# Far tokens' first norm: second half's variance by GpSimd sums and one matmul, first variance ahead of the projection tiles

## What was changed

- The second half's eight squares get places of their own (`sqb`, which lies over `ghb` and `glb`). GpSimd adds them into the first with seven additions, and one matmul (`second_var`) takes the mean. It stands after the first half's key matmuls of block 4.
- The first half's eight variance matmuls and the second half's mean matmul now stand before projection tile `pb` 3 and no longer between `pb` 3 and `pb` 4. The second mean goes to bank 0 and doesn't wait for the first half's centring.
- The low part of key tile 0 is made by GpSimd, no longer by VectorE.
- ScalarE makes all first-half squares before the high parts of the key tiles; its second `rstd` stands after the first half's high part of block 5.
- VectorE centres the second half at once, then makes the low part of key tile 1, and takes `pb` 3 after it. The low part of key tile 2 is made before `finish(1)`; it was made after it.

```diff
--- before.py
+++ after.py
@@ -203,7 +203,7 @@
 
 def low_by(n):
 
-    if n < 3 or n >= PLACE["kb", 0]:
+    if n < 3 or n > PLACE["kb", 0]:
         return "dve"
     if CONV_FIRST <= n < CONV_END:
         return "pool" if STREAM[n][0] == "db" or STREAM[n - 1][0] == "db" else "dve"
@@ -267,7 +267,7 @@
     "w_rest0", "w_rest1", "w_high", "w_low_pool", "w_low_dve", "w_used",
     "silu_done", "prod_done", "prod_hi", "prod_lo", "down_out", "acc_a", "acc_b",
     "a_sum", "a_mean", "a_cent", "a_sq", "a_sqsum", "a_var", "a_log", "a_rstd", "a_scaled", "a_x1_hi", "a_x1_lo",
-    "b_sum", "b_mean", "b_cent", "b_sq", "b_sqsum", "b_log", "b_rstd", "b_scaled", "b_x1_hi", "b_x1_lo",
+    "b_sum", "b_mean", "b_cent", "b_sq", "b_sqadd", "b_sqsum", "b_log", "b_rstd", "b_scaled", "b_x1_hi", "b_x1_lo",
     "x1_own", "x1_moved", "ka_kept", "kb_out", "kb_kept",
     "own_kept", "conv_sig", "glu_done", "tap_done", "tail_saved", "q_set", "gate_done",
     "va_out", "va_kept", "vb_out", "vb_kept",
@@ -340,6 +340,8 @@
         with ExitStack() as c:
             ghb, glb = sb("ghb", [P, 3, TB], F32R, c), sb("glb", [P, 3, TB], F32R, c)
             tmb = sb("tmb", [P, 4, TB], F32, c)
+        with ExitStack() as c:
+            sqb = sb("sqb", [P, KB, CH], F32, c)
         with ExitStack() as c:
             vb_all = sb("vb_all", [P, FAR, D], F32, c)
             lsq = sb("lsq", [P, KB, NQ], F32, c)
@@ -1488,7 +1490,9 @@
 
         def square_slot(n):
 
-            return tmb[:, n % 4 // 2, BOTH[n % 2]]
+            return tmb[:, n % 4 // 2, BOTH[n % 2]] if n < KB else sqb[:, n - KB, :]
+
+        MEAN_BANK = (4, 0)
 
         KEYS_BANK = {(0, 0): 0, (0, 1): 1, (1, 0): 2, (1, 1): 3}
 
@@ -1507,15 +1511,19 @@
 
             def mean(c):
                 pe.wait_ge(S["b_sum"], (KB - 1) * (c + 1))
-                pe.matmul(ps[:, 4, 0:CH], avg[:, :], tmb[:, 2, BOTH[c]], start=True, stop=True).then_inc(S["b_mean"], 1)
-
-            def var(c, some):
-                if c:
-                    pe.wait_ge(S["b_log"], c)
+                pe.matmul(ps[:, MEAN_BANK[c], 0:CH], avg[:, :], tmb[:, 2, BOTH[c]], start=True, stop=True) \
+                    .then_inc(S["b_mean"], 1)
+
+            def first_var(some):
                 for kb in some:
-                    pe.wait_ge(S["b_sq"], KB * c + kb + 1)
-                    pe.matmul(ps[:, 5, 0:CH], avg[:, :], square_slot(KB * c + kb), start=(kb == 0), stop=(kb == KB - 1)) \
+                    pe.wait_ge(S["b_sq"], kb + 1)
+                    pe.matmul(ps[:, 5, 0:CH], avg[:, :], square_slot(kb), start=(kb == 0), stop=(kb == KB - 1)) \
                         .then_inc(S["b_sqsum"], 1)
+
+            def second_var():
+                pe.wait_ge(S["b_log"], 1)
+                pe.wait_ge(S["b_sqadd"], KB - 1)
+                pe.matmul(ps[:, 5, 0:CH], avg[:, :], square_slot(KB), start=True, stop=True).then_inc(S["b_sqsum"], 1)
 
             def keys(c, some, kb):
                 for m in some:
@@ -1538,21 +1546,21 @@
                         pe.wait_ge(S["az_done"], H)
                         pe.wait_ge(S["pb_done"], PB_EARLY)
                         mean(0)
+            first_var(range(3))
+            mean(1)
+            first_var(range(3, KB))
             pb_pe(pe, PB_EARLY)
-            var(0, range(4))
-            pe.wait_ge(S["b_cent"], KB)
-            mean(1)
-            var(0, range(4, KB))
             pb_pe(pe, PB_EARLY + 1)
             pb_pe(pe, PB_EARLY + 2)
             pe.wait_ge(S["acc_b"], DONE + 2 * KB)
+            pe.wait_ge(S["b_cent"], 2 * KB)
             tile_ready(pe, PLACE["kb", 0])
             tile_ready(pe, PLACE["kb", 1])
             for kb in range(KB):
                 pe.wait_ge(S["b_x1_lo"], kb + 1)
                 keys(0, (0, 1), kb)
-                if 2 <= kb < 6:
-                    var(1, (2 * kb - 4, 2 * kb - 3))
+                if kb == 4:
+                    second_var()
             for kb in range(KB):
                 pe.wait_ge(S["b_x1_lo"], KB + kb + 1)
                 keys(1, (0, 1), kb)
@@ -1566,7 +1574,13 @@
                         pool.wait_ge(S["b_sum"], (KB - 1) * c + kb - 1)
                     pool.tensor_tensor(tmb[:, 2, BOTH[c]], acc_b[:, 0, BOTH[c]] if kb == 1 else tmb[:, 2, BOTH[c]],
                                        acc_b[:, kb, BOTH[c]], ALU.add).then_inc(S["b_sum"], 1)
-            lows_to(pool, PLACE["kb", 0])
+            lows_to(pool, PLACE["kb", 0] + 1)
+            for kb in range(1, KB):
+                pool.wait_ge(S["b_sq"], KB + kb + 1)
+                if kb > 1:
+                    pool.wait_ge(S["b_sqadd"], kb - 1)
+                pool.tensor_tensor(square_slot(KB), square_slot(KB), square_slot(KB + kb), ALU.add) \
+                    .then_inc(S["b_sqadd"], 1)
 
         def gap_act(act):
             nc.scalar.preload_act_table_set("natural_log_exp_and_others")
@@ -1575,12 +1589,12 @@
                 for kb in some:
                     n = KB * c + kb
                     act.wait_ge(S["b_cent"], n + 1)
-                    if n >= 4:
+                    if 4 <= n < KB:
                         act.wait_ge(S["b_sqsum"], n - 3)
                     act.activation(square_slot(n), acc_b[:, kb, BOTH[c]], ACT.Square).then_inc(S["b_sq"], 1)
 
             def rstd(c):
-                act.wait_ge(S["b_sqsum"], KB * (c + 1))
+                act.wait_ge(S["b_sqsum"], KB + c)
                 act.activation(tmb[:, 2, BOTH[c]], ps[:, 5, 0:CH], ACT.Ln, bias=eps[:, 0:1]).then_inc(S["b_log"], 1)
                 act.wait_ge(S["b_log"], c + 1)
                 act.activation(tmb[:, 3, BOTH[c]], tmb[:, 2, BOTH[c]], ACT.Exp, scale=-0.5).then_inc(S["b_rstd"], 1)
@@ -1599,17 +1613,18 @@
                 act.copy(kb_all[:, m, BOTH[c]], ps[:, KEYS_BANK[c, m], 0:CH]).then_inc(S["kb_kept"], 1)
 
             highs_to(act, PLACE["pb", PB_EARLY] + 3)
-            squares(0, range(4))
-            highs_to(act, PLACE["kb", 0] + 1)
-            squares(0, range(4, KB))
+            squares(0, range(KB))
             highs_to(act, PLACE["kb", 1] + 1)
             rstd(0)
+            squares(1, range(3))
             for kb in range(KB):
                 high_x(0, (kb,))
-                squares(1, (kb,))
-                if kb == 3:
+                if kb + 3 < KB:
+                    squares(1, (kb + 3,))
+                if kb == 5:
+                    rstd(1)
+                if kb == 6:
                     highs_to(act, PLACE["kb", 1] + 2)
-            rstd(1)
             highs_to(act, PLACE["kb", 1] + 3)
             high_x(1, range(KB))
             for m in range(K_FIRST):
@@ -1631,7 +1646,7 @@
             def centre(c, kb):
                 dve.wait_ge(S["b_mean"], c + 1)
                 dve.wait_ge(S["acc_b"], DONE + KB * c + kb + 1)
-                dve.tensor_tensor(acc_b[:, kb, BOTH[c]], acc_b[:, kb, BOTH[c]], ps[:, 4, 0:CH], ALU.subtract) \
+                dve.tensor_tensor(acc_b[:, kb, BOTH[c]], acc_b[:, kb, BOTH[c]], ps[:, MEAN_BANK[c], 0:CH], ALU.subtract) \
                     .then_inc(S["b_cent"], 1)
 
             def finish(c):
@@ -1658,15 +1673,13 @@
                         centre(0, d - 5)
             for kb in range(3, KB):
                 centre(0, kb)
-            pb_dve(dve, PB_EARLY)
-            lows_dve(dve, PLACE["kb", 0] + 1)
-            for kb in range(4):
+            for kb in range(KB):
                 centre(1, kb)
             lows_dve(dve, PLACE["kb", 1] + 1)
-            for kb in range(4, KB):
-                centre(1, kb)
+            pb_dve(dve, PB_EARLY)
             finish(0)
             pb_dve(dve, PB_EARLY + 1)
+            lows_dve(dve, PLACE["kb", 1] + 2)
             finish(1)
             pb_dve(dve, PB_EARLY + 2)
             lows_dve(dve, PLACE["kb", 1] + 3)
```

## The program it belongs to

```python
def layer_norm(x, g, b):
    mu = jnp.mean(xf, axis=-1, keepdims=True)
    var = jnp.mean(jnp.square(xf - mu), axis=-1, keepdims=True)
    return (xf - mu) * lax.rsqrt(var + LN_EPS) * g + b

x = layer_norm(ALPHA * x + 0.5 * swiglu_half(x, w_ff1_up, w_ff1_down), ln1_g, ln1_b)
h = x @ w_in                      # q | k | v | conv_in | gates
...                               # stick-breaking attention, conv module, gates
x = layer_norm(ALPHA * x + mix, ln2_g, ln2_b)
x = layer_norm(ALPHA * x + 0.5 * swiglu_half(x, w_ff2_up, w_ff2_down), ln3_g, ln3_b)
```

## The kernel as it stood

| | |
|---|---|
| Time, median of 3 | 1313.83 us (1313.16 to 1314.36) |
| Profiled execution, its time | 1313.87 us |
| Span of its slowest core (cores 1308.7 to 1311.8) | 1311.8 us |
| TensorE matmul busy | 1293.9 us, 99% |
| VectorE busy | 621.5 us, 47% |
| ScalarE busy | 488.3 us, 37% |
| GpSimd busy | 329.3 us, 25% |
| Chain that ended last | TensorE 94%, VectorE 3%, ScalarE 1%, issue 1% |
| Granted TensorE clock, by core | 0.997 to 0.998 |

### Profiler output for the unedited kernel

How to read it: one execution, slowest core, us unless ns; L and a number is a source line. 1 busy time by engine, 2 the same in 40 slices (tenths; PEclk the granted TensorE clock), 3 DMA queues, 4 the chain that set the end, 5 groups by cost and what they waited for, 6 DMA issues and landing times.

```text
span 1311.7 us, 21833 instructions; the slowest of 8 cores (1308.7 to 1311.8 us)
## 1 busy us (share of the span) xinstructions
PE 1291.0 (98%) x9123; PEld 1253.4 (96%) x9123; DVE 621.8 (47%) x1064; ACT 487.9 (37%) x714; POOL 329.1 (25%) x169
## 2 busy tenths in 40 slices
PE   8999999999999999999999999999999999999997
PEld 7999999999999999999999988998998999999997
DVE  3323222223676785867841421468667866320001
ACT  5333442223553442534423322347436555210002
POOL 2655655557102010020134524222240000000000
PEclk9999999999999999999999999999999999999999
DMA  6654344341354352433565314112131211578991
GB/s 190 199 158 125 114 130 128 112 129 65 113 148 128 117 162 82 165 124 125 159 154 157 123 49 145 65 65 65 49 124 43 76 50 64 177 257 264 299 293 44
DMA packets 52345, 171.75 MB, mean 131 GB/s; under 512 B 7956, under 2 KB 10644, under 8 KB 52248
## 3 DMA queue, kind: packets, MB, share of 16 engines
q1 hardware_dynamic: 46304, 158.02, 38.8%
q0 software_dynamic: 2304, 8.39, 2.0%
q10 hardware_dynamic: 3640, 3.96, 1.4%
HBM read 167.92 MB, written 2.42 MB: 130 GB/s over the span
## 4 chain that ended last, share of the span: by engine, by line
PE 92%; DVE 3%; ACT 1%; DMA 1%; issue 1%; SPq 1%; POOL 0%; DVEq 0%; ACTq 0%
PE ps L522 38%; PE ps L844 11%; PE ps L548 9%; PE ps L649 7%; PE ps L535 4%; PE ps L1709 4%; PE ps L990 3%; PE ps L1700 3%; PE ps L1968 3%; PE ps L537 2%; PE ps L1504 1%; DMA acc_a<-in_xa_t 1%; PE ps L1771 1%; PE ps L1755 1%; PE ps L1226 1%
## 5 line engine op out<-in xcount | busy, mean ns | idle before, releaser
L460 POOL TENSOR_TENSOR wl<-raw,wh 128x1024 fp32r<-128x1024 f32 x117 | 282.3, 2425 | 587.7 <-ACT wh L455 587.4
L455 ACT CAST wh<-raw 128x1024 fp32r<-128x1024 f32 x202 | 208.4, 1045 | 344.7 <-PE ps L522 122.3
L522 PE MATMUL ps<-xb,wh 128*128 128x320 f32 x1408 | 266.0, 310 | 0.0
L522 PEld LDWEIGHTS ps<-xb,wh 128*128 128x128 f32 x1408 | 220.4, 188 | 4.6 <-issue 4.0
L522 PE MATMUL ps<-xa,wh 128*128 128x388 f32 x800 | 206.9, 340 | 0.3 <-POOL wl L460 0.3
L522 PE MATMUL ps<-xb,wl 128*128 128x320 f32 x704 | 160.4, 309 | 0.0
L522 PEld LDWEIGHTS ps<-xa,wh 128*128 128x128 f32 x800 | 145.9, 188 | 0.6 <-issue 0.6
L522 PE MATMUL ps<-xa,wl 128*128 128x388 f32 x400 | 135.9, 340 | 0.0
L460 DVE TENSOR_TENSOR wl<-raw,wh 128x1024 fp32r<-128x1024 f32 x85 | 103.2, 1223 | 39.3 <-ACT wh L455 39.1
L522 PEld LDWEIGHTS ps<-xb,wl 128*128 128x128 f32 x704 | 117.9, 188 | 0.0
L921 DVE TENSOR_TENSOR acc_b<-acc_b,ps 128x640 f32<-128x640 f32 x80 | 65.6, 821 | 98.2 <-PE ps L844 98.2
(11 more groups left out here) (253 smaller groups left out, 2283.8 us busy)
## 6 DMA issues: line engine op xcount, KB each, us to landing
raw<-in_w_tiles SPq DMA_DIRECT2D x226, 512.0 KB, 4.4
w_ring<-in_w_tiles SPq DMA_DIRECT2D x66, 512.0 KB, 5.4
acc_b<-in_xb_t SPq DMA_DIRECT2D x8, 320.0 KB, 4.8
raw<-in_w_tiles SPq DMA_DIRECT2D x4, 256.0 KB, 7.9
acc_a<-in_xa_t ACTq DMA_DIRECT2D x4, 194.0 KB, 8.1
acc_a<-in_xa_t SPq DMA_DIRECT2D x4, 194.0 KB, 9.8
x_scratch<-cy ACTq DMA_DIRECT2D x1, 528.0 KB, 3.2
out_k_t<-ka ACTq DMA_DIRECT2D x1, 528.0 KB
```

Source lines behind the costliest of these rows:

```text
L455: act.copy(high(n), place(PLACE_OF[n])).then_inc(S["w_high"], 1)
L460: eng.tensor_tensor(low(n), place(PLACE_OF[n]), high(n).bitcast(F32), ALU.subtract) \
L522: mm = pe.matmul(out, w(n, kb * P, (kb + 1) * P), x[:, part, kb, cols], start=(kb == 0 and k == 0), stop=(kb == KB - 1 and k == 2))
```

## Timing with the edit

The edit hardly moved the run time (+0.20%).

The changed kernel took 1317.02 us against 1314.51 us for the kernel before (medians of 15 executions each). The ratio is 1.0020, 95% interval 1.0013 to 1.0028: it became slower by some 2.5 us, where 2.0 us less were forecast.

A forecast was written before the change was run, and what follows sets the result against it. In the gap TensorE was taken as nearly always busy but waiting for normalized blocks, the second wait coming from VectorE. Sum: 1313.83 - 1.45 (second half's keys earlier) - 0.6 (key tile 2's low part) = 1311.8 us, between 1310.4 and 1313.7.

The forecast's parts named there:

- Seven variance matmuls fewer are 3.8 us less work for TensorE.: In the gap, at 0.54 us per variance matmul, seven fewer were to save TensorE 3.8 us of work.
- The first keys start as before.: First half's key matmuls were to start near 984.75; a wait for squares of about 0.6 us replaces one of 0.55 us.
- The additions take 0.99 us each and end before the new matmul's turn at 989.2.: GpSimd's seven additions, 0.99 us each, were to end near 988.2, making the second rstd ready near 991.0 instead of 995.7.
- The strongest way to the other side: additions at 1.5 us hold TensorE at the new matmul.: Additions beside finish(0) end near 991.9, TensorE stands 2.7 us, time about 1314.5 us; slower had chance 0.04.
- The second half's keys start 11.55 us after the first half's.: Second half's key matmuls were to start near 996.3 instead of 997.77, with the first half's near 984.75: 1.45 us won.
- Key tile 2's low part leaves the chain, worth 0.6 us.: Between the second half's keys and the far stage, VectorE's low part of key tile 2 drops out: 0.6 us won.

## Review

### Why the prediction was wrong

**The main cause.** GpSimd's seven additions of squares run beside VectorE's `finish` of the first half (which scales each 128-feature block and makes its low part), and most VectorE operations that meet one take about 1.16 us instead of 0.54 us. The blocks come late, TensorE waits at blocks 1 to 3, and the new variance matmul gets its turn late. Without the additions the kernel was level with the one before (1333.29 against 1333.55 us, ratio 1.0002, interval 0.9992 to 1.0012), where the changed kernel was 2.5 us slower (ratio 1.0020), and the gap (from the last down projection to the far stage) fell from 34.7 to 31.9 us on cores alike in the second half's keys. Put into the kernel before, with nothing else changed but a wait for them that came to nothing, the additions lengthened that gap from 31.9 to 33.15 us.

Point by point:

- *Seven variance matmuls fewer are 3.8 us less work for TensorE.* Right: its busy time fell from 1293.9 to 1290.0 us. It was not worth its size, since TensorE then waited 5.5 us for blocks, against 2.0 us before.
- *The first keys start as before.* Nearly: 11.5 us after the last down projection instead of 11.1 us. This too was the additions: the first two operations of `finish` took 2.02 us beside them, and with the additions taken out they took 1.00 us and the first keys started at 11.0 us without a wait, although VectorE's low part of key tile 1 still took 2.34 us beside GpSimd's low part of key tile 0 (1.22 us when VectorE was alone with it).
- *The additions take 0.99 us each and end before the new matmul's turn at 989.2.* This is the step that failed. The price came from additions beside VectorE operations that read one input from PSUM (adding `ps` into `acc_b`), where neither engine slowed the other; the new ones stand beside operations with two large inputs in SBUF. The matmul had its turn at 991.6. Even then it did not wait for the sum (last addition's end 991.3) but for VectorE's blocks: the loss ran over VectorE, which the prediction took at full speed.
- *The strongest way to the other side: additions at 1.5 us hold TensorE at the new matmul.* The cause was named and the road was wrong. GpSimd's mean per addition was 1.2 us (8.2 us busy for seven); it was VectorE that took twice its time. The price given, +0.7 us, was too low because it left out both that and the clock, and the chance of 0.04 for a slower kernel was low for the same reason.
- *The second half's keys start 11.55 us after the first half's.* They started 14.5 us after (13.0 us before). Without the additions it was 12.2 to 12.4 us, on cores whose granted clock lay near 0.81 for some 5 us of the first half's keys. On two cores without the additions that had the full clock there (and useless matmuls in TensorE's waits) it was 11.9 us. So some 0.3 us of this term were wrong in any case, in the handovers between ScalarE, VectorE and TensorE behind the second rstd; which of them is not shown. Waits of 1.24 us at block 6 and 1.90 us ahead of the second half's keys remain without additions.
- *Key tile 2's low part leaves the chain, worth 0.6 us.* Right in kind and half the size: on the core that kept its clock it was 7.43 us from the second half's first key to the far stage, against 7.76 us before. The last key matmul of the kernel before had started 0.49 us ahead of the far stage, so there never were 0.6 us to win.
- *Not in the sum at all: the clock.* Behind the waits the granted clock fell to 1.2 GHz on seven of eight cores (in the second half's keys, on one of the seven already in block 7 of the first half's), and the second half's keys took 8.7 to 8.9 us instead of 7.4 us. From the first half's first key to the second's TensorE had been busy for 9.3 of 14.6 us on the slowest core; before it was 11.6 of 13.0 us. With five useless matmuls in the two longest waits all cores kept 2.4 GHz in the second half's keys, and the gap was 1.3 us shorter (33.4 instead of 34.7 us) on cores with like waits in the first half.

The order on ScalarE, the second rstd ahead of the high parts of blocks 6 and 7, is a smaller cause: with it put last, the gap fell by 1.6 us to 33.1 us, still 1.2 us over the kernel before. The three prices overlap and must not be added: 2.8 us for the additions, 1.6 us for the order and 1.3 us for the clock were each measured with the rest of the changed kernel as it was, and the whole loss of gap is 2.8 us. With additions and clock fall both away, the kernel took 1331.78 us against 1333.55 us (ratio 0.9989, 0.9979 to 0.9999, that is 1.5 us less). So a gain of the forecast kind existed, with 1.1 to 1.3 us less gap rather than 2.0. Another 0.4 us of it, by estimate, was taken by the lower clock in the first half's keys on that chip.

The Trainium skill, page "SBUF — State Buffer", section "SBUF: two separate sides", states that VectorE and GpSimd share a pair of ports to SBUF which one instruction holds whole, and that a VectorE operation with two SBUF inputs needs it against a GpSimd one that reads SBUF. By that rule GpSimd's additions would delay `finish` and not VectorE's additions into `acc_b` from PSUM, and the trace of the changed kernel agrees: 1.16 us against 0.54 us in the one case, 0.49 us unchanged in the other.

### What to carry to other kernels

GpSimd is not a free engine when VectorE is the one that feeds the bottleneck: ask not only how long its new instructions take but which VectorE instructions lie beside them and whether those read two tiles in SBUF, and price these at about twice their time, as measured here. A price read from a stretch where the neighbour reads one input from PSUM did not hold where it read both from SBUF. And after a change that makes TensorE wait more, look at its granted clock in the stretch behind the waits, core by core; here 1.3 us of the loss lay there.

### What the runs showed of the hardware that was not expected

- The delay goes both ways in turns: of VectorE's operations beside the additions some took 1.16 us and others 0.54 us, and of GpSimd's additions one took 0.87 us and others up to 1.58 us. For 1024 columns VectorE's subtraction went from 1.22 to 2.34 us beside GpSimd's own of 2.37 us.
- The granted clock fell to 1.2 GHz behind waits of at most 1.9 us each, and whether it fell differed between cores that ran the same instructions. Core 0 kept it with waits of 0.94, 0.49, 1.00, 1.35, 0.25 and 1.90 us. Core 3 had the same ones up to 1.35 us and was at half clock by the keys of block 7; it took 8.88 us from the second half's first key to the far stage instead of 7.43 us.
- On the two other chips there was a granted clock of 0.81, between the two levels, in stretches of some 5 us and more. Where it lay over the first half's keys, five blocks took 4.8 us instead of 4.4 us.
